# VectorE's order in HGRN and GLA heads, and a third output tile at the end of the GLA heads

**Profile.** One profiled execution on the slowest core, in us unless ns is written; L12 is line 12 of the kernel. 1 busy time (PEld: TensorE's weight loads), 2 busy tenths in 40 slices (PEclk: granted clock), 3 DMA queues, 4 the chain that ended last, 5 costly groups with the idle time before them and its releaser, 6 DMA issues.

```text
span 2708.9 us, 51467 instructions
## 1 busy us (share of the span) xinstructions
PE 2630.3 (97%) x19038; PEld 2507.8 (93%) x19038; DVE 1790.2 (66%) x2815; ACT 1337.5 (49%) x2376; POOL 1404.9 (52%) x1505
## 2 busy tenths in 40 slices
PE   7999999999999999999999999999999999999997
PEld 7999999998889999999999999797888789999996
DVE  7877865654537787757778775262636267787855
ACT  6565555332246566554655654222223246566553
POOL 4777743442325877723777764040403125778732
PEclk9999999999989999999999999999999999999998
DMA  3223322221122323232233234243424322323231
GB/s 134 91 84 106 94 93 84 64 81 49 48 63 74 99 86 101 89 103 78 68 105 94 87 98 166 86 142 105 137 102 145 109 102 78 98 85 103 91 103 51
DMA packets 109048, 255.76 MB, mean 94 GB/s; under 512 B 12496, under 2 KB 37216, under 8 KB 108800
## 3 DMA queue, kind: packets, MB, share of 16 engines
q1 hardware_dynamic: 96192, 206.73, 24.1%
q0 software_dynamic: 12608, 45.75, 4.6%
HBM read 227.65 MB, written 24.77 MB: 93 GB/s over the span
## 4 chain that ended last, share of the span: by engine, by line
PE 64%; DVE 5%; ACT 2%; issue 2%; DVEq 0%; POOL 0%; ACTq 0%
PE ps L1041 30%; PE ps L619 13%; PE ps L597 13%; PE ps L901 1%; PE ps L965 1%; PE ps L909 1%; ACT wh L1174 1%; DVE wl L1748 1%; DVE ff_x_low L1969 1%; PE ps L886 1%; DVE ff_hidden_sums L2093 1%; PE ps L929 1%; DVE ff_x_sums L1961 0%; DVE wl L1990 0%; PE ps L946 0%
## 5 line engine op out<-in xcount | busy, mean ns | idle before, releaser
L1990 DVE TENSOR_TENSOR wl<-ps,wh 128x512 fp32r<-128x512 f32 (+1 forms) x480 | 303.6, 632 | 132.3 <-POOL wh L2726 63.1
L1748 DVE TENSOR_TENSOR wl<-raw,wh 128x1024 fp32r<-128x1024 f32 x168 | 225.5, 1342 | 209.5 <-ACT wh L1174 204.4
L1041 PE MATMUL ps<-ff_x_high,wh 128*128 128x288 f32 x1152 | 339.2, 294 | 3.6 <-DVE wl L1990 3.6
L1041 PE MATMUL ps<-ff_x_low,wh 128*128 128x288 f32 x1152 | 339.9, 295 | 0.0
L1041 PE MATMUL ps<-ff_x_high,wl 128*128 128x288 f32 x1152 | 339.1, 294 | 0.0
L1174 ACT ACTIVATE wh<-raw 128x1024 fp32r<-128x1024 f32 x169 | 178.5, 1056 | 322.0 <-PE ps L597 161.0
L1350 ACT ACTIVATE ps<-ff_w_sums 128x512 f32<-128x512 f32 (+1 forms) x352 | 190.9, 551 | 263.8 <-POOL ff_w_sums L2750 261.5
L619 PE MATMUL ps<-xh,wh 128*128 128x288 f32 x1248 | 296.5, 319 | 15.5 <-DVE wl L1748 10.8
L1990 DVE TENSOR_TENSOR ff_more_low<-ps,ff_more_high 128x512 fp32r<-128x512 f32 (+1 forms) x348 | 219.1, 630 | 77.6 <-POOL ff_more_high L2726 60.2
L619 PE MATMUL ps<-xh,wl 128*128 128x288 f32 x1248 | 270.0, 298 | 0.0
L619 PE MATMUL ps<-xl,wh 128*128 128x288 f32 x1248 | 268.7, 297 | 0.0
(11 more groups left out here) (393 smaller groups left out, 7346.4 us busy)
## 6 DMA issues: line engine op xcount, KB each, us to landing
raw<-in_w SPq DMA_DIRECT2D x169, 512.0 KB, 3.5
raw<-in_w SPq DMA_DIRECT2D x288, 256.0 KB, 2.6
raw<-in_w SPq DMA_DIRECT2D x192, 192.0 KB, 2.4
rS<-in_s_ret POOLq DMA_DIRECT2D x28, 512.0 KB, 7.4
out_ret_s<-rS POOLq DMA_DIRECT2D x28, 512.0 KB, 3.8
x<-in_xT SPq DMA_DIRECT2D x8, 288.0 KB, 5.8
out_yT<-x SPq DMA_DIRECT2D x8, 288.0 KB, 2.5
S<-in_s_hgrn POOLq DMA_DIRECT2D x4, 512.0 KB, 3.8
```

What stands on the lines that cost most here:

```text
L1041: last = nc.tensor.matmul(bank(w, q), lhsT=slot(w, q, wt)[:, t], rhs=rhs, start=(k == 0 and (wt, r) == (0, 0) and q in (1, 5, 2)), stop=(k ...
L1748: nc.vector.tensor_tensor(wl[:, n.mod(2), :], raw[:, n.mod(NRAW), :], wh[:, n.mod(2), :], ALU.subtract)\
L1990: nc.vector.tensor_tensor(slot(w, q, 1)[:, c], src[:, c], slot(w, q, 0)[:, c], ALU.subtract)\
```

**Old kernel.**

- median of 3 runs: 2710.45 us (2708.95 to 2716.5)
- profiled execution, its own time: 2710.72 us
- span of the trace: 2708.9 us
- TensorE busy (PE): 2630.3 us, 97%
- VectorE, ScalarE, GpSimd busy: 66%, 49%, 52%
- granted TensorE clock, whole span: 0.99
- HGRN and GLA heads in the trace: about 421 to 775 us
- granted TensorE clock, 612 to 681 us / 681 to 775 us / 745 to 778 us: 0.94 / 0.90 / 0.79

**Computes.**

```python
def mixer_hgrn2_gla(x, s_hgrn, s_gla, lb, w_in, w_gk2, b_gk, gn_a, gn_b, w_out):
    qa, fa, ia, ga, qb, kb, vb, lrb, gb = split_cols(x @ w_in, AB_SIZES)
    fz = fa.astype(F32)
    log_f = jnp.log(lb + (1.0 - lb) * jax.nn.sigmoid(fz))
    ka = (1.0 - lb) * jax.nn.sigmoid(-fz)
    oa, s_hgrn = chunk_gated_linear_attention(heads(jax.nn.silu(qa), H_A), heads(ka, H_A),
                                              heads(ia, H_A), heads(log_f, H_A), s_hgrn)
    oa = merge(rmsnorm(oa, gn_a)) * jax.nn.silu(ga)
    log_a = jax.nn.log_sigmoid((lrb @ w_gk2 + b_gk).astype(F32)) / GLA_GATE_NORM
    ob, s_gla = chunk_gated_linear_attention(heads(qb * (DK_B ** -0.5), H_B), heads(kb, H_B),
                                             heads(vb, H_B), heads(log_a, H_B), s_gla)
    ob = merge(rmsnorm(ob, gn_b)) * jax.nn.silu(gb)
    return jnp.concatenate([oa, ob], axis=-1) @ w_out, s_hgrn, s_gla
```

**Change tried.** VectorE's program order changes inside each group. In HGRN heads the split of the fourth unit's weights comes behind the last level and no longer ahead of the picked scores of level 5. In GLA groups the second values are taken out of PSUM ahead of level 4, and picked scores and level 6 (then 7) come ahead of a weight split and a gate.

At the end of the GLA heads a third output tile is computed with the first two: it has its own weight buffers (`third_high` by ScalarE, `third_low` by VectorE) and its own pair of PSUM banks (6 and 7). Its blocks 0 to 3 stand ahead of the second head norm, 4 and 5 behind it, 6 and 7 behind the last blocks of the first two tiles. The sample states' product moves ahead of the outputs, its taking out of PSUM ahead of the heads' outputs on VectorE. The low halves of the last pair's `hid` go from GpSimd to VectorE.

```diff
     at[0] = free
+    third_high = sb("third_high", [D], F32R, where=at[0])
     z1 = sb("z1", [T])
     s1 = sb("s1", [T])
     s2 = sb("s2", [T])
+    third_low = sb("third_low", [D], F32R, where=at[0])
...
-            if not following:
-                between[5, 1] = between[5, 1][1:]
...
                     put_in(k)(3)
+                pe.wait_ge(S("lo_made"), count("lo_made", n + (2 * ns + 3)))
+                pe.wait_ge(S("turned_out"), count("turned_out", G("turned_out", 2 * ns + 4)))
+                third_blocks(range(4))
                 head_norm(ns, i, pair, 1)
+                third_blocks(range(4, NB - 2))
                 for block in (NB - 2, NB - 1):
                     for k in range(2 * ns, 2 * ns + 2):
                         unit(n + k, u + k, hin, NB, ks=[block], before=mixed)
-                    if block == NB - 2:
-                        state_sample()
+                third_blocks(range(NB - 2, NB)).then_inc(S("unit"), 1)
+
+        def third_blocks(ks):
+
+            for k in ks:
+                mixed(k)
+                w = slice(k * P, k * P + P)
+                for j, (wt, x_) in enumerate(((third_high, hid[0]), (third_high, hid[1]), (third_low, hid[0]))):
+                    for a in range(2):
+                        last = nc.tensor.matmul(ps[:, 6 + a, 0:TH], lhsT=wt[:, w], rhs=x_[:, k, a * TH:(a + 1) * TH],
+                                                start=(k == 0 and j == 0), stop=(k == NB - 1 and j == 2))
+            return last
...
-                for m in range(2, NB):
+                for m in range(3, NB):
                     unit(n + m, u + m, hin, NB)
...
             output(0)
             if ns == 2:
                 head_root(ns, i, pair, 0)
+                if not following:
+                    third = n + (2 * ns + 2)
+                    r = third.mod(NRAW)
+                    act.wait_ge(S(f"landed{r}"), landed(third)[1])
+                    act.wait_ge(S("gate"), count("gate", G("gate", 2)))
+                    nc.scalar.activation(third_high[:, :], raw[:, r, :], ACT.Copy).then_inc(S("hi_made"), 1)
                 output(1)
...
                 for m in range(NB):
-                    split(n + (m + 2), u + (m + 1))
+                    if m:
+                        split(n + (m + 2), u + (m + 1))
                     norm_prep(norm + 1, m, lambda: x_new(m))
...
             picked(2)
-            level(4)
             if ns == 2:
                 dve.wait_ge(S("turned"), count("turned", G("turned", 2)))
                 scaled(vf[:, :], u + 1)
+                level(4)
                 split(n + 3)
                 picked(3)
                 level(5)
                 heads_output(*previous)
                 gate_scaled(0)
+                picked(4)
+                level(6)
                 split(n + 4)
                 gated(0)
-                picked(4)
-                level(6)
+                picked(5)
+                level(7)
                 gate_scaled(1)
                 split(n + 5)
-                picked(5)
-                level(7)
                 gated(1)
             else:
+                level(4)
                 picked(3)
                 level(5)
...
                 gate_scaled(0)
-                split(n + 3)
                 picked(5)
                 level(7)
+                split(n + 3)
                 gated(0)
             picked(6)
...
+                sample_states(2, None, 1)
                 for r in range(2):
                     heads_output(2, None, 1, 1, heads=[r])
-                sample_states(2, None, 1)
+                    if r == 0:
+                        third = n + 6
+                        dve.wait_ge(S("hi_made"), count("hi_made", third + 1))
+                        dve.wait_ge(S("kl"), count("kl", group_count("kl", 2, None, 1, 7)))
+                        dve.wait_ge(S("scores"), count("scores", group_count("scores", 2, None, 1, 16)))
+                        nc.vector.tensor_tensor(third_low[:, :], raw[:, third.mod(NRAW), :], third_high[:, :], ALU.subtract)\
+                            .then_inc(S("lo_made"), 1)
+                    dve.wait_ge(S("omixh"), count("omixh", group_count("omixh", 2, None, 1, r + 1)))
+                    nc.vector.tensor_tensor(hid[1][:, NB - 2 + r, :], hout[r], hid[0][:, NB - 2 + r, :], ALU.subtract)\
+                        .then_inc(S("omixl"), 1)
                 n, u = n + 4, u + 4
                 for m in range(NB):
-                    add_to_x(m, u + m, 1.0)
-                    split(n + (m + 2))
+                    add_to_x(m, u + m, 1.0, ps[:, 6:8, 0:TH] if m == 2 else None)
+                    if m:
+                        split(n + (m + 2))
...
-            if pair == 1:
-                heads_low(2, None, 1, 1)
```

More of the change, by code:

```diff
@@ L1758, in scaled, with add_to_x @@
             nc.vector.tensor_tensor(two(dst), pair_of(u), two(rinv[:, :]), ALU.mult).then_inc(S(f"taken{u.mod(2)}"), 1)
-        def add_to_x(m, u, scale):
+        def add_to_x(m, u, scale, banks=None):
             dve.wait_ge(S("unit"), count("unit", u + 1))
-            nc.vector.scalar_tensor_tensor(out=two(x[:, m, :]), in0=pair_of(u), scalar=scale, in1=two(x[:, m, :]),
+            nc.vector.scalar_tensor_tensor(out=two(x[:, m, :]), in0=pair_of(u) if banks is None else banks,
+                                           scalar=scale, in1=two(x[:, m, :]),
                                            op0=ALU.mult, op1=ALU.add).then_inc(S(f"taken{u.mod(2)}"), 1)
```

**Predicted.** TensorE was taken to bound the kernel (97% busy). Waits inside the heads 7.5 us, the end of the GLA heads net 4 us and fewer slow stretches 2 us sum to 13.5 us: 2697 us, range 2688 to 2705.

**Outcome.** Change in run time: -0.62%.

The changed kernel takes 2694.51 us (median of 4, 2692.14 to 2701.04) against 2712.14 us: a ratio of 0.9938, 95% interval 0.9925 to 0.9952. That is 17.6 us or 0.65% faster; 13.5 us had been forecast, and the time lies in the range.

A forecast was written before the change was run, and what follows sets the result against it.

The forecast's parts named there:

- The waits inside the heads: HGRN and GLA heads: VectorE doing wanted work first removes 2 of 3.1, 5 of 6.7 and 0.5 of 2.5 us: 7.5 us.
- The end of the GLA heads: Third output tile's matmuls fill TensorE's waits and VectorE takes the last low half, less delays they bring: net 4 us.
- The clock: Stage of HGRN and GLA heads: fewer gaps on TensorE should also spare some slow stretches of matmuls: 2 us.
- The way to the other side: Six groups: late splits, two microseconds each; third tile's blocks slow ahead of head norm; ends near 2720 us; slower 0.04.

**Why the prediction was right, and where it was not.**

The main cause of the measured outcome is VectorE's new order in the HGRN and GLA groups. Put alone into the kernel before, it brought 2700.35 us against 2711.9 us, 11.5 us of the 17.6 us, and TensorE's waiting in the heads fell from 15.63 to 5.05 us.

**The waits inside the heads: right in kind, counted too small.** The prediction counted 7.5 of the 12.3 us that TensorE waited for decayed queries, picked scores and values, because GpSimd or ScalarE would end some of these waits instead. They hardly did: 1.6 us is left, so 10.7 us went. The wait of 3.0 us in the second GLA pair shows why so much could go. In VectorE's timeline of the kernel before, a split and a gate stand ahead of the picked scores, and both are slow there:

```profile
716.71 0.76 DVE L1758 TENSOR_TENSOR gate<-ps,rinv 128x576 f32<-128x576 f32 x1
718.37 2.12 DVE L1748 TENSOR_TENSOR wl<-raw,wh 128x1024 fp32r<-128x1024 f32 x1 [0.91 <-ACT wh L1174]
720.41 1.95 DVE L1840 TENSOR_TENSOR gate<-gate,s 128x576 f32<-128x576 f32 x1
722.28 0.97 DVE L1804 COPY_PREDICATED att<-masks,ps 128x256 f32<-128x256 int32 x2
```

The same stretch in the changed kernel:

```profile
706.00 0.76 DVE L1779 TENSOR_TENSOR gate<-ps,rinv 128x576 f32<-128x576 f32 x1
706.67 1.02 DVE L1826 COPY_PREDICATED att<-masks,ps 128x256 f32<-128x256 int32 x2
...
715.23 1.22 DVE L1769 TENSOR_TENSOR wl<-raw,wh 128x1024 fp32r<-128x1024 f32 x1
716.37 1.97 DVE L1862 TENSOR_TENSOR gate<-gate,s 128x576 f32<-128x576 f32 x1
718.26 0.99 DVE L1826 COPY_PREDICATED att<-masks,ps 128x256 f32<-128x256 int32 x2
```

The picked scores now follow the taken gate at once, and the split comes when nobody waits. The 1.6 us that stayed stand behind the second gate, 1.97 us, still ahead of the next picked scores. HGRN heads gave their part: with their old order put back in the changed kernel the four heads took 3.95 us longer at full clock (2 us had been counted), and the kernel 2703.66 us against 2696.98 us on the same chip.

**The end of the GLA heads: the step that failed.** The prediction moved 6.4 us of the third tile's work into TensorE's waits, gained 0.8 us on the last low half, took off 1.7 us for the held-up head norm, 1.94 us for the moved sample product and 1 us for the next split, and came to a net of 4 us. As named these terms add up to 2.6 us; 4.3 us come out only if the 1 us is set against the 1.7 us for which TensorE had waited for that split before. Measured alone, the new end took 2710.49 us against 2711.9 us, with 1 inside the interval of the ratio (0.9984 to 1.0003). TensorE's waiting from the state product of the second GLA pair to the last output tile's addition went only from 6.66 to 5.88 us. The way from that state product to the last two blocks of the first two tiles sets the end, and it is as long as before: 30.68 us before (740.07 to 770.75), 30.25 us after (726.47 to 756.72). It took in the sample product (1.87 us) and the third tile's first four blocks (4.93 us, where 1.5 us of waiting had stood), and kept its length mainly because the low half took 0.85 us less and matmuls on it ran at the higher clock, as the second outputs (1.95 us for 3.58) and the head norm (0.98 us for 2.30). Two of the delays were counted too small. The first four blocks held up the head norm by about 3.3 us (its squares were ready at 746.20, it began at 749.51) and not 1.7, since their 24 matmuls took 4.93 us, partly at the slow level of the clock. And the split for the fourth tile left 2.1 us open and not 1, because ScalarE makes the next norm's high half and squares (0.78 and 0.67 us) ahead of that split (759.92 us); in the kernel before the split came first. With the four blocks moved behind the head norm the kernel took 2695.84 us, no clear gain over the changed kernel's 2694.51 and 2696.98 us: the 1.5 us wait ahead of the norm came back, and the norm ran at the slow level again (2.29 us). Whether that holds at an equal clock stays open.

**The clock: right in direction, 2 us counted, about 4.9 us found.** The same 2786 matmuls between the first norm sum and the last tile's addition are busy 381.06 us instead of 386.88. About 0.9 us of this difference is not the clock, since it came back at full clock with the old order of the HGRN heads. The largest part, 2.56 us, lies at the end of the GLA heads, where the kernel before had a long slow stretch:

```profile
756.00:760.00 4.00, 3.91 (x20) 3.52 (x18) 0.73 (x1) 0.00 (x0) 0.00 (x0) 0.50 0.00 0
760.00:764.00 4.00, 2.50 (x5) 1.56 (x6) 0.00 (x0) 3.43 (x6) 1.39 (x1) 0.50 0.00 0
```

At 0.50, the 1.2 GHz level, the second outputs' sixteen matmuls took 3.58 us; in the changed kernel, at 2.4 GHz, 1.95 us. Its own fall at this place is shorter and comes later:

```profile
744.00:748.00 4.00, 4.00 (x22) 3.95 (x22) 1.41 (x2) 3.17 (x5) 0.00 (x0) 0.63 0.42 131
748.00:752.00 4.00, 4.00 (x27) 3.79 (x27) 0.00 (x0) 1.38 (x3) 0.00 (x0) 0.95 0.00 0
```

Ten executions of the changed kernel had a mean granted clock of 0.9907 against 0.9882 in 25 of the kernel before; at 1.94 us for 0.001, the slope among executions of the same kernel, that is an estimate of 4.9 us. Neither half of the change shows the rise by itself: the order alone had 0.9888 (4 executions) and the new end alone 0.9888 (10). Nor is it there without the third tile: the rest of the change had 0.9874 (5 executions) and a mean time of 2703.2 us against 2696.0 us. So the tile, worth little at an equal clock, goes with the higher clock once the order is new; by what mechanism stays open.

**The way to the other side** that the prediction named, weight splits that arrive after TensorE wants them, did not come: no wait for `wl` is listed inside the heads. Its second half, the third tile's blocks at the slow rate ahead of the head norm, did come (4.93 us for 24 matmuls), but took back only most of the end's gain (0.78 us of waiting is left of 4). That the sum came near (13.5 us against 17.6 us) is in part luck: the waits inside the heads came out 3 us larger, the end 3 us smaller, and the clock gave about 3 us more.

**What to carry to other kernels.**

An engine that serves the bottleneck in program order should do first what the bottleneck waits for next: moving a weight split and a gate behind the picked scores, at no cost, gave two thirds of this gain. Work that is moved into a wait pays only if the chain that ends the wait gets no longer; count what stands ahead of each link at the clock that the rows show there. A part that shows no gain alone can still matter beside another: the new end alone gave nothing clear, yet the changed kernel without the third tile took 7.3 us longer in the mean. Where executions differ by the clock, take waiting (length less busy time) from the traces and compare times at one clock.

**What the runs showed of the hardware.**

The granted clock is not the same in two executions of one program. Between the state products of the fourth HGRN head and the first GLA pair the changed kernel was granted 0.97 in one execution (65.98 us) and 1.00 in the other (64.46 us), with the same 0.6 us of waiting. It also fell in places where TensorE had not waited: in the changed kernel 592 to 600 us was granted 0.85 and then 0.72, with TensorE busy 4.00 us in each 4 us, right behind the short matmuls of a head's outputs; its last wait before that was 0.35 us at 587.06. The Trainium skill, "TensorE: Matmul & The Clock Gate" (Part 1: The HAM clock gate), calls the number of slow matmuls at the start of a kernel "run-variable". The 1.5 us between these two executions lie in the middle of a kernel, of which the page does not speak.

VectorE's products of two SBUF tiles are slower beside GpSimd's. The gate's product of 128x576 takes 0.75 us at 731.50 in the kernel before, where GpSimd starts its next product only 0.53 us later, and 1.95 us at 720.41, while GpSimd makes a low half in 2.38 us. Taking the gate out of PSUM takes 0.76 us at 716.71, beside GpSimd's `kl`, and the same 0.76 us at 727.53, where GpSimd makes nothing. The Trainium skill, "GPSIMD Engine Reference" (Specifications), says that the two engines share SBUF interfaces, with contention for VectorE instructions with two SBUF inputs; the trace agrees, 1.95 us against 0.75.
